# Two additions of each gated sum on GpSimd (POOL) instead of VectorE, in a four-layer transformer kernel

## What was changed

On VectorE, the products of all three branches stay, those of the second and third branch in place in `gates`. The addition of the second branch's product to `hn` is made by POOL, once a new semaphore (`s_two`) says that both products are there. VectorE waits for POOL (`s_summed`) before it adds the third branch's product, and does so after it has freed the third branch's banks. The banks of the second and third branch are thus freed after two products instead of after two products and two additions.

```diff
@@ gpsimd
             for l in range(2):
                 w.layer(l)
                 row(w)
+                for n in range(2):
+                    e.wait_ge(s_two, 2 * l + n + 1)
+                    for t in range(T):
+                        y = hn[:, t, n * 512:(n + 1) * 512]
+                        i = e.tensor_tensor(y, y, gates[:, t, D + n * 512:D + (n + 1) * 512], ALU.add)
+                    i.then_inc(s_summed, 1)
                 row(w)
@@ vector
                         for t in range(T):
                             gt_ = gates[:, t, br * D + n * 512:br * D + (n + 1) * 512]
                             y = hn[:, t, n * 512:(n + 1) * 512]
-                            if br == 0:
-                                i = v.tensor_tensor(y, gt_, banks[t][:, :], ALU.mult)
-                            else:
-                                w.link(v.tensor_tensor(gt_, gt_, banks[t][:, :], ALU.mult))
-                                i = v.tensor_tensor(y, y, gt_, ALU.add)
+                            i = v.tensor_tensor(y if br == 0 else gt_, gt_, banks[t][:, :], ALU.mult)
                         w.link(i)
                         e.sem_inc(B.free)
+                        if br == 1:
+                            e.sem_inc(s_two)
+                        if br == 2:
+                            e.wait_ge(s_summed, 2 * l + n + 1)
+                            for t in range(T):
+                                y = hn[:, t, n * 512:(n + 1) * 512]
+                                i = v.tensor_tensor(y, y, gates[:, t, 2 * D + n * 512:2 * D + (n + 1) * 512], ALU.add)
+                            w.link(i)
                         if br == 2:
                             e.sem_inc(s_y2)
                         if n == 1 and br == 1:
                             for q in range(2):
                                 turned_group(w, q, None)
```

More of the change, by code:

```diff
@@ L324, in build @@
         s_bias = sem("s_bias")
+        s_two = sem("s_two")
+        s_summed = sem("s_summed")
         s_half = sem("s_half")
```

## The computation

```python
def hybrid_layer(x, mem, pos, g_mix, w_in, w_pa, w_pb, w_pm, w_o, ...):
    h = rms_norm_2(x, g_mix)
    z = h @ w_in
    ...
    gates = jax.nn.sigmoid(z[..., o3:].reshape(B, S, N_BRANCH, D_MODEL))
    o_a = dilated_mixer(...)       # B, S, 128
    o_b = moba_attn(...)           # B, S, 384
    o_m = memory_attn(...)         # B, S, 256
    y = (gates[:, :, 0] * (o_a @ w_pa) + gates[:, :, 1] * (o_b @ w_pb)
         + gates[:, :, 2] * (o_m @ w_pm))
    x = x + y @ w_o
    ...
```

## The kernel as it stood

| | |
|---|---|
| time, median of 3 | 2307.05 us (2306.58 to 2310.33) |
| the profiled execution | 2306.95 us, span 2304.9 us |
| PE busy | 2232.2 us (97%) |
| DVE busy | 1728.3 us (75%) |
| ACT busy | 1411.5 us (61%) |
| POOL busy | 111.0 us (5%) |
| chain that ended last | PE 86%, issue 7%, DVE 4%, ACT 3% |
| gate products and sums of layer one | 1671.2 to 1695.2 us in the span |

### One profiled run, no edit

The page is one execution under the profiler, slowest core; times in us unless marked ns, Lnnn a source line. Parts: engine busy times, 40 slices in busy tenths (PEclk is TensorE's granted clock), DMA queues, the critical chain, the costliest instruction groups (busy, mean ns, idle before and its releaser), DMA issues.

```text
span 2304.9 us, 36700 instructions
## 1 busy us (share of the span) xinstructions
PE 2232.2 (97%) x11898; PEld 1906.2 (83%) x11898; DVE 1728.3 (75%) x2310; ACT 1411.5 (61%) x1901; POOL 111.0 (5%) x113
## 2 busy tenths in 40 slices
PE   8999998999999999999999999899989999998998
PEld 7889986788888888888888888688879878887987
DVE  7856656479898989898989989766476546657654
ACT  4264445448787878788787878644645434564543
POOL 8400005000000000000000000000000000000000
PEclk9999998999999999999999999899999999999999
DMA  6235553059999999999999999754345555434554
GB/s 224 74 128 184 182 194 116 10 215 366 359 356 357 358 350 361 345 365 347 363 361 353 374 348 366 300 183 147 128 158 198 186 189 174 146 128 160 193 188 146
DMA packets 152642, 557.81 MB, mean 242 GB/s; under 512 B 16913, under 2 KB 17041, under 8 KB 152337
## 3 DMA queue, kind: packets, MB, share of 16 engines
q1 hardware_dynamic: 152032, 554.53, 66.5%
q10 hardware_dynamic: 432, 1.02, 0.1%
HBM read 554.44 MB, written 1.05 MB: 241 GB/s over the span
## 4 chain that ended last, share of the span: by engine, by line
PE 86%; issue 7%; DVE 4%; ACT 3%; DMA 1%; POOL 0%; DVEq 0%; SPq 0%; ACTq 0%; POOLq 0%
PE L L1819 58%; PE L L1872 10%; PE L L2290 5%; PE TB L1887 2%; PE L L1836 2%; PE SC L2050 1%; PE SC L2191 1%; PE L L1990 1%; PE SC L2199 1%; DVE wlo L1016 1%; ACT SMX L653 1%; PE SC L1957 1%; PE L L1881 1%; PE L L2100 1%; ACT whi L557 0%
## 5 line engine op out<-in xcount | busy, mean ns | idle before, releaser
L1016 DVE TENSOR_TENSOR wlo<-deep,whi 128x1024 fp32r<-128x1024 f32 x675 | 796.0, 1222 | 57.7 <-ACT whi L557 39.1
L557 ACT ACTIVATE whi<-deep 128x1024 fp32r<-128x1024 f32 x675 | 706.2, 1060 | 124.0 <-PE L L1819 118.9
L1016 DVE TENSOR_TENSOR wlo<-raw,whi 128x1024 fp32r<-128x1024 f32 x368 | 446.0, 1227 | 275.3 <-ACT whi L557 269.1
L557 ACT ACTIVATE whi<-raw 128x1024 fp32r<-128x1024 f32 x368 | 383.1, 1058 | 332.9 <-PE L L1819 192.0
L1819 PE MATMUL L<-whi,xhi 128*128 128x512 f32 (+1 forms) x1200 | 474.0, 395 | 4.1 <-issue 3.1
L1819 PE MATMUL L<-whi,xlo 128*128 128x512 f32 (+1 forms) x1200 | 466.9, 389 | 0.0
L1819 PE MATMUL L<-wlo,xhi 128*128 128x512 f32 (+1 forms) x1200 | 466.8, 389 | 0.0
L1819 PEld LDWEIGHTS L<-whi,xhi 128*128 128x128 f32 x1200 | 226.0, 188 | 53.9 <-DVE wlo L1016 5.7
L1819 PEld LDWEIGHTS L<-whi,xlo 128*128 128x128 f32 x1200 | 225.9, 188 | 47.9
L1819 PEld LDWEIGHTS L<-wlo,xhi 128*128 128x128 f32 x1200 | 226.2, 188 | 44.3
L1819 PE MATMUL L<-whi,mhi 128*128 128x512 f32 x448 | 175.9, 393 | 0.0
(11 more groups left out here) (327 smaller groups left out, 3454.6 us busy)
## 6 DMA issues: line engine op xcount, KB each, us to landing
deep<-wm SPq DMA_DIRECT2D x679, 512.0 KB, 5.6
raw<-w SPq DMA_DIRECT2D x368, 512.0 KB, 4.1
mbuf<-mem SPq DMA_DIRECT2D x2, 1024.0 KB, 8.3
const<-const SPq DMA_DIRECT2D x1, 1312.0 KB, 7.3
out<-hn SPq DMA_DIRECT2D x2, 512.0 KB, 2.6
h<-x ACTq DMA_DIRECT2D x1, 512.0 KB, 4.8
h<-x SPq DMA_DIRECT2D x1, 512.0 KB, 4.5
mbuf<-gfin SPq DMA_DIRECT2D x1, 512.0 KB, 4.0
```

What stands on the lines that cost most here:

```text
L557: act(whi[:, p % SLOTS, :], slots[:, slot, :], ACT.Copy).then_inc(w.s.hi, 1)
L1016: v.tensor_tensor(wlo[:, p % SLOTS, :], slots[:, (p - first) % len(loaded), :], whi[:, p % SLOTS, :].bitcast(F32), ALU.subtract).then_inc( ...
```

## Measured

About level: a run takes 0.23% less time than it did.

| | before | changed |
|---|---|---|
| median, runs compared here | 2310.24 us (12 runs) | 2303.12 us (12 runs, 2300.32 to 2308.61) |
| ratio, 95% interval | | 0.9977 (0.9966 to 0.9987) |
| the profiled execution | 2306.95 us, span 2304.9 | 2301.56 us, span 2299.6 |
| mean granted clock in it | 0.986 | 0.987 |

What follows compares the result with a forecast made beforehand. VectorE was taken to bound the gated-sum stage, TensorE the rest. Per layer 2.8 us removed less 1.6 to 2.2 us given back leaves 0.6 to 1.2 us, 1.2 to 2.4 us over two: 2305.3 us, range 2301.5 to 2309.

Steps and rivals of the forecast that it cites:

- That VectorE bounds the stage: Behind the attention of the two three-branch layers: VectorE nearly always busy from 1674.95 to 1695.24, its work setting the end.
- That freeing the bank moves forward by 1.4 us and TensorE follows: Second branch's bank: freed at about 1676.3 instead of 1677.7, so TensorE's next chunk starts some 1.4 us earlier.
- That 1.6 to 2.2 us of the 2.8 us taken off VectorE come back, because it waits for POOL: VectorE's last additions: POOL's two take 3.2 us or more, VectorE has 2.6 us of work before needing them.
- a possible extra of up to 1.2 us: Gated sum: if POOL and the wlo pass hold each other up, up to another 1.2 us goes.
- The price of a POOL addition, 1.6 us: POOL's 128x512 pass with one tensor input, 1.6 us; two additions estimated at 3.2 us or more, since they read two.
- the sum, 0.6 to 1.2 us a layer and 1.2 to 2.4 us in all: Net gain at TensorE's last wait for the gated sum: 2.8 us removed, less 1.6 to 2.2 us given back, per layer.
- The way to slower, POOL additions of 3.6 us each: VectorE idles some 4 us in each half, about 10 us in all, 2317 us; slower by over 0.2% had chance 0.08.
- The chances: Whole kernel: faster by over 0.2% 0.09, within 0.2% 0.83, slower by over 0.2% 0.08.

## Afterwards

### Why the prediction was right in direction and range, and too small

The stage is the sum over the three gated branches, in two halves, once in each of two layers. The main cause of the gain is its new order on VectorE, more than the work that POOL takes over. With both additions left on VectorE, but made behind the two products and behind the free of the PSUM banks, the stage fell from 24.21 to 23.37 us at full clock; with POOL making one of them as well it was 23.08 us. These 0.84 us have two parts. Freeing the banks before the additions lets TensorE's next chunk, and with it a panel that VectorE waits for, come earlier: 0.36 us. Making the two products together and then the two additions saves 0.12 us four times, and did so too where POOL added and the banks were freed last. In a layer in which TensorE drops to half clock in that chunk, the earlier free is worth 1.0 to 1.3 us. POOL's own part is 0.29 us of a full-clock layer, about a quarter.

**That VectorE bounds the stage.** Right. With the second branch's addition left out altogether the stage fell to 20.7 us.

**That freeing the bank moves forward by 1.4 us and TensorE follows.** Right. The wait for a freed bank at the start of the second half is gone, 3.8 us of such waits in a layer became 2.2 us. The prediction named this and then gave it no term in its sum.

**That 1.6 to 2.2 us of the 2.8 us taken off VectorE come back, because it waits for POOL.** Too little, and by another way. The additions were worth 2.65 us of the stage on VectorE (23.37 us with them, 20.72 us without), and 2.36 us came back (23.08 us with POOL making them). VectorE was not held by its wait for POOL's result: its last additions began 0.15 us after its products, with POOL done 0.2 us before. What comes back does so in the passes that make the weights' remainders (wlo), which took 2.37 and 2.26 us instead of 1.23 us while POOL read SBUF. Without POOL's additions they took 1.23 us. The prediction had that only as a possible extra of up to 1.2 us. The price of a POOL addition, 1.6 us as a multiplication of another line gave, was too high: it takes 1.27 us undisturbed. The Trainium skill, "SBUF — State Buffer", section "Who interferes with whom", says that a VectorE instruction with two SBUF inputs contends with a GpSimd instruction that reads SBUF, that the contention is an exclusive lock, and that with at most one SBUF input, outside the 2-port modes, there is none. The trace agrees: wlo (two inputs in SBUF) grew by 1.1 us, about one POOL addition, and the xlo passes and gate products (one input in PSUM) ran beside POOL at their old 1.42 us for four and 1.27 us for two. The Trainium skill, "GPSIMD Engine Reference", section "Performance versus the Vector engine", has an addition 1.96 times as long on GpSimd as on VectorE at 2048 elements; here it is 1.27 to 0.69 us, 1.84 times, at 512.

**The step that failed: the sum, 0.6 to 1.2 us a layer and 1.2 to 2.4 us in all.** It counted only work taken off VectorE less what comes back, and put the new order at nothing. At full clock the stage gains 1.13 us, which lies inside the term, but by luck: the prediction's kind of sum gives 0.29 us (2.65 less 2.36), and the other 0.84 us are from the order. It also had no term for a layer in which TensorE drops to half clock. There the kernel before needs 25.47 us and the changed one 23.45 to 23.70 us, 1.8 to 2.0 us less. The stretch costs the kernel before 1.3 us, nearly all in VectorE's wait for the panel (1.54 us instead of 0.28 us), and the changed one 0.4 to 0.6 us (a wait of 0.26 or 0.53 us instead of none), since TensorE begins the chunk in question while VectorE still has two additions to make. Of the seven profiled layer-two stages five had such a stretch, not all in that chunk. At equal granted clock the change is worth 3.7 us (plus or minus 0.8) in the first 12 runs and 2.9 us (0.9) in 11 more, against 1.8 us forecast.

**The way to slower, POOL additions of 3.6 us each.** It didn't come: the longest addition in POOL's rows took 2.25 us. Its own terms, 7.2 us of POOL less 2.6 us of cover, give 4.6 us of idle time a half and some 13 us in all, not the 4 and 10 us that were put down.

**The chances.** The first comparison gave 5.3 us less, 0.23%, to which 0.09 had been given; the second gave 0.07%. The difference between the two lies in executions of the unchanged kernel too: its median was 2310.24, 2307.41 and 2307.18 us in three sets of runs. The effect itself, some 3.3 us or 0.14%, belongs to "within 0.2%". That the clock of the first set of runs before was lower is likely but was not recorded, and stays open.

### What to carry to other kernels

Free the PSUM banks right after the last instruction that reads them, make independent products together, and put what only touches SBUF behind: this gave 2.3 us (plus or minus 0.9) of about 3.3 us here, compared at equal clock, and needs no second engine. An elementwise addition moved to GpSimd ran freely here beside VectorE work that reads at most one operand from SBUF; beside subtractions of two SBUF tensors it came back nearly in full. Letting the giving engine wait idle for the other one, as with the banks freed last, costs more than the addition did (2310.58 us against 2307.18 us). When a change is worth 0.1%, compare executions at equal granted clock, and the length of the changed stage rather than the span.

### What the runs showed of the hardware

- POOL's 128x512 f32 addition takes 1.27 us undisturbed. A multiplication of the same size by a per-partition scalar, with one tensor input, took 1.56 us at the least of twelve.
- Two 128x512 products and two additions that alternate on VectorE, followed by the free of the banks, took 0.12 us longer up to the next piece of work than the same four with the products first.
- A half-clock stretch of TensorE in the same chunk cost the stage 1.3 to 1.4 us (25.47 and 25.63 us against 24.21 us) where VectorE's next panel hung on that chunk with no slack, and 0.4 to 0.6 us where the chunk had begun earlier.
- When a two-input VectorE pass and POOL's additions begin together they alternate: the 1.23 us pass lasted 2.37 us and POOL's second addition 2.25 us.
- The mean granted clock of an execution lay between 0.983 and 0.989 for the same program, and each 0.001 was worth 1.35 us, a scatter of some 8 us that covers the whole effect of this change. Between the kernel before and the changed one the half-clock stretches from 370 to 480 us differed in length (clock 0.77 and 0.86 in the two windows of one, 0.83 and 0.91 in those of the other) although the program is the same up to there.
